# w_out in half-tiles, peer_wq in quarter-tiles, and w_ple_gate with its rows in another order

### What does this kernel compute?

```python
def reference(x, p, ...):
    h = layer_norm(x, ...)
    z = h @ w_in + b_in                       # 2048 x 13344 weights: attention, GLA and gate inputs
    ...
    merged = sigmoid(gate_a) * (y_na @ w_proj_a) + sigmoid(gate_b) * (o @ w_proj_b)
    h = layer_norm(ALPHA * h + merged @ w_out, ...)
    ple = (p @ w_ple) * sigmoid(h @ w_ple_gate)
    y_c = peer(h, peer_wq, ...)               # q = h @ peer_wq picks 128 experts per token;
    ...                                       # rows of peer_u and peer_v are gathered for them
    return layer_norm(ALPHA * h + y_c + ple, ...)
```

### What does the change do?

The host lays out three matrices anew before the launch. `_pieces` stores each tile of w_out as two blocks of 128 x 1024 numbers and each tile of peer_wq as four blocks of 128 x 512; the load then brings two pieces of 4 KB, or four of 2 KB, for every partition. w_ple_gate keeps its rows whole, but row 8 i + j of a tile is stored at place 16 j + i. What stands in SBUF afterwards is the same as before.

```diff
--- before.py
+++ after.py
@@ -70,6 +70,7 @@
             "pb": KC, "wo": KC, "wq": KC, "pg": KC, "ple": PLE // P}
 
 LEAD, TRAIL = 10, 10
+DMA_ENGINES = 16
 
 
 def _stream():
@@ -320,13 +321,19 @@
 
                 wide = {"gg": C_GG, "ga": C_GA, "gb": C_GB, "gv": C_GV}
                 narrow = {"gq": C_GQ, "nq": C_NQ, "gk": C_GK, "nk": C_NK, "nv": C_NV}
-                whole = {"pa": w_proj_a, "pb": w_proj_b, "wo": w_out, "wq": peer_wq, "pg": w_ple_gate, "ple": w_ple}
+                whole = {"pa": w_proj_a, "pb": w_proj_b, "ple": w_ple}
                 s = slot(AT[m, k])
                 if m in wide:
                     return s, w_in[k * P:(k + 1) * P, wide[m]:wide[m] + D]
                 if m in narrow:
                     src = w_in[2 * k * P:2 * (k + 1) * P, narrow[m]:narrow[m] + D // 2]
                     return s.rearrange("p (c n) -> p c n", c=2), src.rearrange("(c p) n -> p c n", p=P)
+                if m == "wo":
+                    return s.rearrange("p (c n) -> p c n", c=2), w_out[k].rearrange("c p n -> p c n")
+                if m == "wq":
+                    return s.rearrange("p (c n) -> p c n", c=4), peer_wq[k].rearrange("c p n -> p c n")
+                if m == "pg":
+                    return s, w_ple_gate[k].rearrange("j i n -> i j n")
                 if m in whole:
                     return s, whole[m][k * P:(k + 1) * P, :]
                 if m == "rank":
@@ -1224,6 +1231,11 @@
     return c
 
 
+def _pieces(w, n):
+
+    return w.reshape(KC, P, n, D // n).transpose(0, 2, 1, 3)
+
+
 def _shared(a):
 
     import numpy as np
@@ -1254,8 +1266,9 @@
         folded[n % 4, :, n // 4 * FW:(n // 4 + 1) * FW] = tables[name].reshape(FOLD, FW)
     return {"vectors": vectors, "folded": folded, "w_in": w,
             "w_rank": w_rank.reshape(KC, P, 64).transpose(1, 0, 2).reshape(P, KC * 64), "decay_up": up,
-            "w_proj_a": a["w_proj_a"][0], "w_proj_b": a["w_proj_b"][0], "w_out": a["w_out"][0], "w_ple": a["w_ple"][0],
-            "peer_wq": a["peer_wq"][0], "w_ple_gate": a["w_ple_gate"][0],
+            "w_proj_a": a["w_proj_a"][0], "w_proj_b": a["w_proj_b"][0], "w_ple": a["w_ple"][0],
+            "w_out": _pieces(a["w_out"][0], 2), "peer_wq": _pieces(a["peer_wq"][0], 4),
+            "w_ple_gate": a["w_ple_gate"][0].reshape(KC, DMA_ENGINES, -1, D).transpose(0, 2, 1, 3),
             "keys": a["peer_sub_keys"][0].reshape(HP, NKEYS, P).transpose(2, 0, 1).reshape(P, HP * NKEYS),
             "peer_u": a["peer_u"][0], "peer_v": a["peer_v"][0]}
```

### What does the profiler show before the change?

One profiled execution on the slowest core, in us unless ns is written; L12 is line 12 of the kernel. 1 busy time (PEld: TensorE's weight loads), 2 busy tenths in 40 slices (PEclk: granted clock), 3 DMA queues, 4 the chain that ended last, 5 costly groups with the idle time before them and its releaser, 6 DMA issues.

```text
span 802.2 us, 6530 instructions; the slowest of 8 cores (790.2 to 802.2 us)
## 1 busy us (share of the span) xinstructions
PE 536.2 (67%) x2876; PEld 252.3 (31%) x2876; DVE 146.5 (18%) x245; ACT 64.4 (8%) x114; POOL 95.8 (12%) x72
## 2 busy tenths in 40 slices
PE   2899998678999999779776666764521000156664
PEld 2436664345967667556410001101000000000000
DVE  3122000003012001001000001006204997500001
ACT  1244110000002011011000001001000000000000
POOL 0000000000000000000000000000113888332300
PEclk9969999987668888788665555657555555555555
DMA  8999999999998999999999999999997999999995
GB/s 235 314 330 327 334 334 334 338 336 337 335 318 255 313 332 339 332 331 341 339 339 339 336 346 336 342 335 337 339 341 256 313 344 339 339 337 340 340 337 174
DMA packets 41755, 259.99 MB, mean 324 GB/s; under 512 B 4256, under 2 KB 4384, under 8 KB 15744
## 3 DMA queue, kind: packets, MB, share of 16 engines
q1 hardware_dynamic: 32176, 190.81, 71.5%
q0 software_dynamic: 9552, 68.78, 25.3%
HBM read 259.31 MB, written 0.26 MB: 324 GB/s over the span
## 4 chain that ended last, share of the span: by engine, by line
DMA 55%; PE 33%; POOL 4%; ACT 3%; DVE 2%; issue 1%; SPq 0%; POOLq 0%; DVEq 0%; ACTq 0%
PE psum L389 32%; DMA weight_ring<-peer_v,expert_index 13%; DMA weight_ring<-w_in 12%; DMA weight_ring<-peer_wq 7%; DMA weight_ring<-w_out 6%; DMA weight_ring<-w_ple 5%; POOL weight_ring L381 4%; DMA weight_ring<-w_ple_gate 3%; DMA weight_ring<-w_proj_b 3%; DMA weight_ring<-peer_u,expert_index 3%; DMA weight_ring<-w_proj_a 2%; DMA x_normed<-x_in 1%; DVE weight_ring L1172 1%; PE psum L405 1%; DVE decay_logs L930 1%
## 5 line engine op out<-in xcount | busy, mean ns | idle before, releaser
L389 PE MATMUL psum<-h_features,weight_ring 128*128 128x160 f32 (+2 forms) x800 | 162.3, 371 | 14.4 <-DMA weight_ring<-w_in 14.3
L389 PEld LDWEIGHTS psum<-h_features,weight_ring 128*128 128x128 f32 (+1 forms) x800 | 145.0, 220 | 45.4 <-DMA weight_ring<-w_in 23.8
L389 PE MATMUL psum<-weight_ring,expert_weight_sel 128*32 128x512 f32 x256 | 61.9, 1060 | 121.5 <-DVE expert_weight_sel L1165 85.4
L389 PE MATMUL psum<-weight_ring,transposed_a 128*32 128x512 f32 x384 | 76.0, 894 | 50.2 <-DMA weight_ring<-w_ple_gate 32.4
L381 POOL DMA_INDIRECT weight_ring<-peer_u,expert_index x32 | 57.3, 1789 | 354.1 <-PE psum L389 344.5
L389 PE MATMUL psum<-weight_ring,h_features 128*32 128x512 f32 (+1 forms) x640 | 75.7, 593 | 9.0 <-DMA weight_ring<-w_in 9.0
L1172 DVE SCALAR_TENSOR_TENSOR weight_ring<-weight_ring,x_normed 128x2048 f32<-128x2048 f32 x32 | 72.0, 2288 | 9.7 <-DMA weight_ring<-peer_u,expert_index 9.5
L389 PEld LDWEIGHTS psum<-weight_ring,expert_weight_sel 128*32 128x32 f32 x256 | 6.5, 140 | 176.9 <-issue 89.8
L389 PEld LDWEIGHTS psum<-weight_ring,transposed_a 128*32 128x32 f32 x384 | 10.1, 132 | 106.0 <-DMA weight_ring<-w_ple_gate 53.0
L381 POOL DMA_INDIRECT weight_ring<-peer_v,expert_index x32 | 36.0, 1125 | 60.7 <-PE psum L389 49.6
L389 PE MATMUL psum<-weight_ring,transposed_b 128*32 128x512 f32 x128 | 29.5, 1022 | 16.9 <-DMA weight_ring<-w_out 16.2
(11 more groups left out here) (172 smaller groups left out, 268.6 us busy)
## 6 DMA issues: line engine op xcount, KB each, us to landing
weight_ring<-w_in SPq DMA_DIRECT2D x104, 1024.0 KB, 21.8
weight_ring<-w_proj_b SPq DMA_DIRECT2D x16, 1024.0 KB, 25.1
weight_ring<-w_out SPq DMA_DIRECT2D x16, 1024.0 KB, 25.8
weight_ring<-peer_wq SPq DMA_DIRECT2D x16, 1024.0 KB, 25.8
weight_ring<-w_ple_gate SPq DMA_DIRECT2D x16, 1024.0 KB, 27.5
weight_ring<-w_proj_a SPq DMA_DIRECT2D x8, 1024.0 KB, 19.7
x_normed<-x_in SPq DMA_DIRECT2D x4, 512.0 KB, 9.1
weight_ring<-w_ple SPq DMA_DIRECT2D x2, 1024.0 KB, 41.9
```

What stands on the lines that cost most here:

```text
L389: return pe.matmul(dst, lhs, rhs, start=start, stop=stop, skip_group_check=True)
```

### How fast was the old version?

| what | value |
|---|---|
| time, median of 3 executions | 806.57 us (805.74 to 807.26) |
| span of the profiled execution, its slowest core | 802.2 us |
| TensorE matmul busy | 536.2 us, 67% of the span |
| DMA, mean busy share of 16 engines | 9 tenths or more in nearly every fortieth of the span |
| DMA bytes | 259.99 MB, mean 324 GB/s |
| DMA queues | 71.5% by SyncE's loads, 25.3% by GpSimd's |

### What was predicted before the run?

The prediction took the DMA engines to bound the kernel wherever the change acts, with small pieces hidden and a little gained from neighbouring reads: 806.6 - 1.6 = 805.0 us, range 799.5 to 812.0 us.

### What happened to the run time?

The kernel now needs 3.4% more time.

| | before | after |
|---|---|---|
| time, median of 4 executions each | 806.15 us (804.85 to 807.26) | 833.16 us (832.23 to 834.64) |
| ratio, with its 95% interval | | 1.0344 (1.0322 to 1.0366) |
| span of the profiled execution (its own time after: 832.23 us) | 802.2 us | 830.1 us |
| DMA bytes and packets | 259.99 MB, 41755 | 259.99 MB, 49947 |
| mean rate over the span | 324 GB/s | 313 GB/s |

What follows compares the result with a forecast made beforehand.

Steps and rivals of the forecast that it cites:

- the loads bound the kernel: Loads of w_out, peer_wq and w_ple_gate: DMA engines set the pace; 48 loads of 1 MB occupy about 148 us.
- a loss there reaches the end almost one for one: From those loads to the kernel's end: any gain or loss carries through, since the gathers behind wait for the same ring.
- the gate can only gain a little, by neighbouring reads: Three matrices' loads, w_ple_gate included: bytes unchanged, only the rate can change, and neighbouring reads may bring a little.
- small pieces are hidden: Loads in 4 KB and 2 KB pieces: memory behind the engines is the limit, so smaller pieces cost nothing.
- cores with equal packets end 1.5% apart: Ends of the cores, 790.2 to 802.2 us with identical bytes: read as a rate difference set by memory.
- this way: Cost per piece in w_out (about 2 us) and peer_wq (up to 5.5): near 814 us; slower by over 0.2%, chance 0.30.
- neighbouring reads bring 1 to 2 us: Loads of the three matrices: neighbouring reads gain half of the 1.5% difference over most of 148 us.
- the 1.6 us that the sum took off: Gain from neighbouring reads in the three matrices' loads, subtracted from 806.6 us to give 805.0 us.
- the 148 us: Time the 48 loads of the three matrices occupy, at 3.08 us per tile and 341 GB/s.

### Why was the prediction wrong?

It forecast 805.0 us, at most 812, and the kernel took 833.16 us. The main cause is the form in which the loads of the gate matrix, w_ple_gate, now name their source: 16 blocks of 8 rows instead of 128 rows. Of the 27.0 us, those loads lost 21.5 us by the count of bytes, at 238 GB/s where the same 8 KB rows had moved at 339. With the gate alone put back, the kernel was only 0.67% slower than before (0.23% to 1.12%).

**That the loads bound the kernel, and that a loss there reaches the end almost one for one: right.** The loads of the three matrices lost 27.1 us (1.4 + 4.2 + 21.5) on the mean of the cores, and the time rose by 27.0. The fit is closer than the figures warrant, since the whole trace grew by 29.6 us on that mean. What follows the last weight tile took 192.2 us before and 193.2 after.

**That the gate can only gain a little, by neighbouring reads: wrong, and this is the step that failed.** The prediction judged the loads by their bytes and by the size of their pieces. The gate keeps its 8 KB rows, so it was given no way to lose. The prediction took no account of the form in which the load names its source. Before, source and destination are both 128 rows. After, the source is 16 blocks of 8 rows. Storing the rows in their old order, but with 4 KB of padding behind every block so that the form stays 16 x 8, cost 3.08% (2.74% to 3.42%), with the gate at 233 GB/s. So the new order did not cause the loss; the form did.

**What the form does.** It makes the packets longer; why it does was not shown. Before, the median 8 KB packet took 309 ns. In the new gate loads it was 516 ns at the tenth percentile and 613 at the ninety-ninth, up to about twice 309. Loading the gate's old rows by 64 partitions at a time, at their old addresses, gave the same picture: 234 GB/s, against 339 to 344 with all 128, and packets of 572 ns at the median. No record of these traces names the engine or the partition of a packet, so that both loads are slow for one reason is not shown.

As an estimate from the 309 ns, 16 engines whose packets all take 618 ns, twice as long, move 212 GB/s, less than the 238 of the change. When the gate was loaded by 64 partitions, one core began at 210 GB/s and rose to 309 within 50 us, while the slowest core stayed near 234. What brings some cores back and leaves others slow was not shown either.

**That small pieces are hidden: wrong.** The reasoning was that cores with equal packets end 1.5% apart, so that their rates differ and the memory is the limit, not the engine. That was the author's inference from the two spans. The trace before does not bear out the first half. The slowest core was already 7.7 us of its 12.0 us behind the fastest when their first waits for w_out began, core 0 and then core 6:

```profile
425.51 26.20 DMA weight_ring<-w_out
...
417.78 26.32 DMA weight_ring<-w_out
```

From there to the landing of the last weight tile they took 184.5 and 182.6 us. So most of the 1.5% is no difference in the rate of these loads. And most 8 KB packets before already stood at a floor, 309 ns at the median, so that a cost per piece can add to the time; what makes the tail was not tested. The prediction also set aside the 328 GB/s of the 4 KB rows of w_in because those lie far apart. The pieces of w_out, side by side, moved at 326 to 331.

The two kinds of small pieces without the gate's change cost 0.67%, which on 806.15 us makes about 811.6, inside the range and on the slow side of the forecast. The prediction named this way with about 2 us for the halves of w_out and 5.5 us for the quarters of peer_wq. Measured by stretch, the halves lost 1.4 us and the quarters 4.2 us in the full change, the quarters 1.7 to 2.2 us in the later runs, where the kernel before took 794.85 us. The quarters alone raised the time by 0.72% (0.27% to 1.16%). So the way was right, its sizes were upper ends, and the choice against it was wrong.

**That neighbouring reads bring 1 to 2 us: not shown.** No run shows the 1.6 us that the sum took off; in its place the gate's loads lost 21.5 us. At 238 GB/s in the new form they hide whatever neighbouring rows might give, and no load with neighbouring reads and all 128 partitions in the old form was tried. Half of 1.5% of the 148 us is also 1.1 us, not 1.6.

### What carries over to other kernels?

Where the DMA engines are the limit, look at a load's access pattern as a whole, not only at its addresses. Try first to keep 128 rows as the outermost dimension on both sides: here that moved the gate at 339 GB/s, a source of 16 blocks of 8 rows at 238, and loads of 64 partitions at 234. A relayout in HBM that needs another shape to be read back should first be tried in a version that has the shape without the relayout. The DMA share did not show this loss, at 0.99 before and 1.02 after in the gate's stretch; GB/s by stretch and the packets' durations can. And before a spread between cores is read as a spread in rate, look at where in the span the cores part.

### What did the runs show of the hardware?

The median packet took 309 ns for 8 KB before, and 159 for 4 KB (w_out) and 84 for 2 KB (peer_wq) after, which is 9 ns and 37.5 ns per KB. An estimate from it: 4 pieces instead of one add 27 ns to a mean packet of 382 ns, 7% of 49.7 us or 3.5 us on peer_wq, where the stretch lost 4.2 in the full change and 1.7 to 2.2 in the later runs; two pieces add 9 ns, 1.2 us on w_out, where it lost 1.4. What the 9 ns that do not grow with the size are made of, the traces do not show.

Loads of 64 partitions in flight together, those of one half and those of the other, did not make up for each other: 234 GB/s on the slowest core, where loads of 128 partitions move at 339 to 344. They did in part on others: on core 7 of the same execution the median packet fell from 604 to 378 ns on the way. So the loss differs from core to core: the 16.8 MB of w_ple_gate took between 66 and 83 us on the eight cores of that one execution.
